# Delaying GpSimd's affine steps of the last 512 tokens of each layer norm until the block is normalised

## The edit

For block 2 of every layer norm except the very last one, the affine step of chunk c waits until VectorE has normalised chunk 7, instead of chunk c. Its wait for ScalarE's hT of chunk c stays. Blocks 0 and 1 and the last layer norm are as before; no arithmetic changes.

```diff
                 e.wait_ge(S.vecs, 8)
-                e.wait_ge(S.norm, (l, which, tb, c))
-                if not (which == 2 and l == DEPTH - 1):
+                last = which == 2 and l == DEPTH - 1
+
+                e.wait_ge(S.norm, (l, which, tb, c if tb < 2 or last else 7))
+                if not last:
                     e.wait_ge(S.hA, (l, which, tb, c))
                 e.op.tensor_scalar(xv, xv, vcol(g + l * 8 + c), vcol(b + l * 8 + c), ALU.mult, ALU.add).then_inc(*S.xaff.up((l, which, tb, c)))
```

## The program it belongs to

```python
def _layer_norm(x, g, b):
    xf = x.astype(jnp.float32)
    mu = jnp.mean(xf, axis=-1, keepdims=True)
    var = jnp.mean(jnp.square(xf - mu), axis=-1, keepdims=True)
    y = (xf - mu) * lax.rsqrt(var + LN_EPS) * g.astype(jnp.float32) + b.astype(jnp.float32)
    return y.astype(x.dtype)

def _trunk_layer(x, mods, attend, w_in, w_pool, pool_scale, w_out, ln1_g, ln1_b,
                 w_up, conv_w, conv_b, w_down, ln2_g, ln2_b):
    sh1, sc1, g1, sh2, sc2, g2 = mods
    h = x * (1.0 + sc1) + sh1
    q, k, v, p = _project(h, w_in)
    ...
    x = _layer_norm(DEEPNORM_ALPHA * x + g1 * mix, ln1_g, ln1_b)
    h = x * (1.0 + sc2) + sh2
    ff = _conv_ffn(h, w_up, conv_w, conv_b, w_down)
    x = _layer_norm(DEEPNORM_ALPHA * x + g2 * ff, ln2_g, ln2_b)
    return x, k, v
```

## The kernel as it stood

| what | value |
|---|---|
| median of three runs | 2793.51 us |
| the profiled execution, its own time | 2792.79 us |
| its span (slowest core, core 6) | 2791.3 us |
| spans of the eight cores | 2778.4 to 2791.3 us |
| mean granted TensorE clock, core 6 | 0.915 |
| TensorE matmul (PE) busy | 2358.7 us, 85% |
| VectorE (DVE) busy | 1645.6 us, 59% |
| ScalarE (ACT) busy | 1231.4 us, 44% |
| GpSimd (POOL) busy | 638.0 us, 23% |
| affine steps on GpSimd, 192 of them | 232.5 us, mean 1216 ns |

### Its profile

How to read it: one execution, slowest core, us unless ns; L and a number is a source line. 1 busy time by engine, 2 the same in 40 slices (tenths; PEclk the granted TensorE clock), 3 DMA queues, 4 the chain that set the end, 5 groups by cost and what they waited for, 6 DMA issues and landing times.

```text
span 2791.3 us, 33521 instructions; the slowest of 8 cores (2778.4 to 2791.3 us)
## 1 busy us (share of the span) xinstructions
PE 2358.7 (85%) x11344; PEld 979.3 (35%) x11344; DVE 1645.6 (59%) x2079; ACT 1231.4 (44%) x1640; POOL 638.0 (23%) x526
## 2 busy tenths in 40 slices
PE   2569889999777879999877888999978797999985
PEld 1221234444232224444333123444423223444431
DVE  0365577537567558735566657752756665773555
ACT  1126564314533665503462666530554365551353
POOL 1000143213220034312240004330323002431223
PEclk9776999999987999999999699999999789999997
DMA  9750026435022005535321101644412200322202
GB/s 187 147 93 0 1 46 113 87 66 101 15 40 46 1 16 92 99 59 96 65 40 22 25 1 31 121 83 76 93 23 40 46 1 1 61 54 46 46 1 91
DMA packets 35071, 158.42 MB, mean 57 GB/s; under 512 B 5464, under 2 KB 10840, under 8 KB 20056
## 3 DMA queue, kind: packets, MB, share of 16 engines
q0 software_dynamic: 23200, 139.77, 27.7%
q1 hardware_dynamic: 11704, 16.52, 1.9%
HBM read 287.64 MB, written 8.39 MB: 106 GB/s over the span
## 4 chain that ended last, share of the span: by engine, by line
PE 66%; DVE 12%; ACT 11%; issue 6%; SPq 2%; DMA 1%; POOL 1%; DVEq 0%; ACTq 0%; POOLq 0%
PE ps L555 36%; PE ps L684 7%; PE ps L715 5%; PE ps L719 5%; PE ps L647 3%; PE ps L660 3%; ACT U L810 2%; DVE xT L1098 2%; ACT ysq L855 2%; ACT ybf L854 2%; DVE U L988 2%; PE ps L674 1%; DVE xT L1065 1%; DVE U L966 1%; DVE U L964 1%
## 5 line engine op out<-in xcount | busy, mean ns | idle before, releaser
L555 PE MATMUL ps<-hT,ring 128*128 128x512 bf16 x3552 | 826.9, 392 | 112.3 <-ACT U L774 38.9
L555 PEld LDWEIGHTS ps<-hT,ring 128*128 128x128 bf16 x3552 | 354.2, 100 | 568.2 <-issue 182.6
L1121 DVE SCALAR_TENSOR_TENSOR U<-ps,vecs,U 128x510 f32<-128x510 f32 (+1 forms) x352 | 356.0, 1011 | 193.6 <-ACT U L885 132.8
L500 POOL TENSOR_TENSOR U<-U 128x512 bf16<-128x512 f32 (+1 forms) x176 | 319.3, 1814 | 558.2 <-ACT U L869 504.9
L509 POOL TENSOR_SCALAR xT<-xT,vecs 128x512 f32<-128x512 f32 x192 | 232.5, 1216 | 853.6 <-ACT hT L841 790.5
L885 ACT ACTIVATE U<-ps,vecs 128x512 f32<-128x512 f32 (+1 forms) x176 | 174.4, 991 | 522.1 <-PE ps L715 363.8
L1123 DVE SCALAR_TENSOR_TENSOR U<-ps,vecs,U 128x510 f32<-128x510 f32 (+1 forms) x352 | 357.5, 1016 | 37.4 <-DVE U L1121 0.9
L555 PE MATMUL ps<-U,ring 128*128 128x512 bf16 x1344 | 298.9, 386 | 17.0 <-POOL U L500 17.0
L684 PE MATMUL ps<-U,ring 128*128 128x512 bf16 x1152 | 299.6, 401 | 5.0 <-DVE modsT L919 3.8
L1098 DVE SCALAR_TENSOR_TENSOR xT<-ps,coef,xT 128x512 f32<-128x512 f32 x192 | 143.2, 749 | 210.2 <-PE ps L684 204.2
L890 ACT ACTIVATE U<-ps,vecs 128x512 f32<-128x512 f32 (+1 forms) x176 | 174.1, 989 | 198.5 <-PE ps L555 130.1
(11 more groups left out here) (110 smaller groups left out, 2192.6 us busy)
## 6 DMA issues: line engine op xcount, KB each, us to landing
ring<-w_mod POOLq DMA_DIRECT2D x48, 1024.0 KB, 8.7
ring<-w_up POOLq DMA_DIRECT2D x44, 1024.0 KB, 10.4
ring<-w_dn POOLq DMA_DIRECT2D x16, 896.0 KB, 7.8
ring<-w_out POOLq DMA_DIRECT2D x8, 1024.0 KB, 10.7
ring<-w_dn POOLq DMA_DIRECT2D x8, 1024.0 KB, 8.4
xT<-x_in SPq DMA_DIRECT2D x6, 1024.0 KB, 43.7
y<-xT SPq DMA_DIRECT2D x24, 256.0 KB, 2.0
ring<-w_q POOLq DMA_DIRECT2D x4, 1024.0 KB, 13.0
```

The costliest lines, as they stand in the source:

```text
L500: e.op.tensor_tensor(mT[:, j if j < 14 else j - 14, c0:c0 + n], ta[:, 0:n], tg[:, 0:n], ALU.mult).then_inc(*S.gated.up((l, j, sg)))
L555: m = e.op.matmul(ps[:, 2 * s + h, :], lhs[k], rhs(k, c0 + h * 512, c0 + (h + 1) * 512), k == 0, k == len(lhs) - 1)
L1121: e.op.scalar_tensor_tensor(tv[:, :, 1:L], sv[:, :, 0:L - 1], vcol(cw), tv[:, :, 1:L], ALU.mult, ALU.add).then_inc(*S.conv.up((l, j, sg, a ...
```

## Measured

Run time went up by 0.72%.

With the change the kernel is slower: it took 2808.06 and 2818.35 us, against 2792.9 to 2793.6 us before; the ratio is 1.0072, 95% interval 1.0046 to 1.0097.

A forecast was written before the change was run, and what follows sets the result against it. The prediction took TensorE to bound the kernel over most of its span, with VectorE's block 2 tail on the path at its wait. Seven tails at 1.25 us gave 8.8 us saved, so 2784 us, range 2770 to 2796 us.

The forecast's parts named there:

- what the change does at its place: VectorE's tail of block 2: three steps fall from 1.10 to 0.68 us, about 1.25 us off tail and TensorE's wait.
- the feared way: Four feed-forward stages: delayed affine steps keep 11.47 us, hold the first gate product back 3 to 4 us; about 2798 us.
- the term for TensorE's clock: Behind TensorE's wait: a shorter wait may spare some slow matmuls, perhaps another microsecond in some norms; little counted for it.
- The sum: Seven changed layer norms, each 1.25 us shorter: 7 x 1.25 = 8.8 us off the kernel.
- each shorter wait shortens the kernel by as much: TensorE's wait after block 2 shrinks by about 1.25 us, counted in full for each of seven layer norms.

## Afterwards

### Why the prediction was wrong

**Right: what the change does at its place.** The prediction said that affine steps on GpSimd slow three of VectorE's normalising steps in each block 2, from 0.68 to 1.10 us, and that moving them behind the normalisation takes about 1.25 us off each of seven tails (VectorE's last block of a layer norm). Measured: 12.16 us against 10.92 us, 1.24 us each, and TensorE's wait behind the first one went from 4.67 to 3.43 us. VectorE's steps with two inputs in SBUF, the on-chip memory of the buffers, were slowed beside GpSimd (1.10 us), and the convolution taps, with one input in PSUM, where matmuls write, stay at 0.75 us although affine steps now run beside them. The Trainium skill, page "SBUF — State Buffer", section "Who interferes with whom", says that a VectorE instruction with two SBUF inputs contends with a GpSimd instruction that reads SBUF, and one with at most one SBUF input outside the two-port modes does not; the trace agrees.

**Right: the feared way did not come.** The strongest way to the other side was that the moved affine steps keep their 11.47 us and hold back the first gate product. They took 6.00 us, and the gate product waited for its inputs from VectorE's and ScalarE's chain as before. The kernel did end slower, but by another way.

**Wrong: the term for TensorE's clock.** The sum was 7 x 1.25 = 8.8 us, with the clock as a small bonus: a shorter wait might spare some slow matmuls, "I count little for that". That is the step that failed. The main cause of the loss is that the attention of the third layer ran at 1.2 GHz from its first matmul to its last: it took 108.4 us at a granted clock of 0.50, against 82.7 us at 0.78 before, on all eight cores, which is 25.7 us. Outside this stage core 6 gained 11.7 us, and 25.7 - 11.7 = 14.0 us is what it lost from the first feed-forward stage to the end. The slowest cores of the two traces, 6 before and 2 after, differ in span by 15.2 us: 13.6 us from the first feed-forward stage on, and the rest ahead of the first changed step, where cores differ anyway.

**Wrong as well, and hidden by a sum that nearly fits: that each shorter wait shortens the kernel by as much.** The prediction took 1.25 us seven times. In the first feed-forward stage TensorE's wait did shrink by 1.24 us on core 6, but the clock came back at the same moment of the stage, so TensorE worked 5.6 us at 1.2 GHz behind the wait instead of 4.3 us. By an estimate from these two times, the 1.3 us more at half speed cost about 0.6 us; 0.61 us of the gain was left soon after, and none at the stage's end (324.0 us in both kernels). The prediction had the small term the other way round: a shorter wait might spare slow matmuls. Four shortened tails together brought the third attention only 0.7 to 1.0 us nearer on six of the eight cores, and 4.7 and 4.9 us on the other two. Behind that attention core 6 gained 10.9 us with three shortened tails, 2.0 us of it in the last stage, where nothing was changed. With the delay kept only in the three norms behind the third attention, cores whose attention was as before gained 10 us. So it is in good part luck that 11.7 us lies near the 8.8 us of the sum.

**What set the clock.** Ahead of the third attention TensorE idles for 5.4 us in both kernels until VectorE has finished a pooling step, and its clock falls in that idle time. On core 6 the change brought that attention's start 0.9 us nearer to the first feed-forward stage, and the fall of the clock stayed where it was: 3.03 us ahead of the first score matmul instead of 3.98 us. That this and not the delayed steps made the loss is shown by runs that moved only the attention's start. The changed kernel with one 0.8 us VectorE step more ahead of the third attention had 82.8 us there on all eight cores, and a core took 2407.6 to 2411.7 us from the first feed-forward stage to the end, against 2431.5 to 2435.6 us with the change alone and 2421.4 to 2421.6 us before; it stood at 0.9892 of the kernel before on its chip, where the change alone was not run. The kernel before with 2.5 us more at that place, no affine step moved, had 108.4 us there on seven cores and again in the fourth layer, and stood at 1.0155. All cores of all eight traces together, 256 attention stages in both kernels and their variants, give one table (the lag runs from the fall in the clock records to the first score matmul, the stage from there to the first matmul of the output projection):

| lag, us | stages | length of the stage, us |
|---|---|---|
| 2.60 to 2.64 | 2 | 79.5 |
| 2.68 to 2.75 | 23 | 83.0 |
| 2.91 to 3.10 | 35 | 108.4 |
| 3.411 to 3.477 | 14 | 91.4 |
| 3.480 to 3.563 | 35 | 87.7 to 87.8 |
| 3.564 to 3.649 | 68 | 82.6 |
| 3.71 to 4.00 | 44 | 82.5 to 82.9 |
| 4.23 to 4.26 | 6 | 81.1 |
| 4.74 to 4.79 | 7 | 78.8 |
| 5.54 to 5.86 | 13 | 79.6 to 80.0 |
| 6.47 to 6.49 | 9 | 108.4 |

The lag fixes the length to some tenths of a microsecond, whichever kernel or layer it is. The kernel before happened to sit at lags of 3.6, 4.0 and 2.7 us in its last three layers, all harmless. So the loss is a matter of where this stage came to lie, not a price of delaying the affine steps: with the third attention shifted by 0.8 us, the same change makes a core 10 to 14 us faster than before from the first feed-forward stage to the end, 1.9 to 3.6 us of it in the fourth attention.

**Open.** Why the clock returns at one lag and not at another is not shown; only the lengths are. Nor is it shown where the 10.9 us behind the third attention come from: the three shortened tails there account for 3.7 us at most, and the rest was not taken apart.

### What to carry to other kernels

Where TensorE's clock falls in a short wait ahead of a stage of many small matmuls, read the granted clock of that stage first when a small local change moves the total by more than its own terms; the stage's start, put off by under a microsecond (0.8 us here), helps to tell whether the change or its timing is to blame. Read the like stages behind it too: here the same 0.8 us in the kernel before put the fourth layer's attention at 108.4 us. A shorter wait is worth what the stage's length shows, not what the wait shows: 1.24 us less wait left the first feed-forward stage at 324.0 us. Before a change is dropped as slower, or kept as faster, by less than one per cent, compare the stages in which it has no work; here 25.7 us arose in one of them. A range for a prediction on such a kernel has to hold one such stage falling either way.

### What the runs showed of the hardware that was not expected

TensorE can stay at 1.2 GHz for more than 100 us of nearly gapless work. In the windows of the changed kernel's third attention on core 6, and of the kernel before's, both well behind the start:

```profile
1591.50:1601.50 10.00, 10.00 (x24) 1.60 (x23) 2.81 (x3) 5.16 (x8) 0.00 (x0) 0.50 0.00 1
1621.50:1631.50 10.00, 10.00 (x23) 1.58 (x22) 4.68 (x3) 4.54 (x6) 0.00 (x0) 0.50 0.00 0
```

```profile
1586.90:1596.90 10.00, 8.84 (x34) 2.06 (x32) 4.82 (x4) 8.15 (x12) 0.00 (x0) 1.00 0.00 1
1606.90:1616.90 10.00, 8.93 (x35) 2.11 (x35) 7.00 (x5) 7.70 (x11) 0.00 (x0) 1.00 0.01 2
```

At half clock TensorE counts as busy for 10.00 of 10 us and does 23 or 24 matmuls; at full clock it is busy for 8.84 to 8.93 us and does 34 or 35. The half clock makes TensorE the limit of the stage, and being the limit does not bring the clock back. The Trainium skill, page "TensorE: Matmul & The Clock Gate", section "What's actually happening", has the throttled state as the default and says that "activity releases the throttle"; here 108.4 us of nearly gapless matmuls did not, so for this stage the measurement decides against that sentence.

The second thing is how sharply the outcome turns: a lag of 2.75 us gives 83.0 us, one of 2.91 us gives 108.4 us, and one of 3.60 us 82.6 us again.
